# Expert layer: all up products, then all down products summed in PSUM, with the last 128 tokens served by gathered rows

**Profile.** The page is one execution under the profiler, slowest core; times in us unless marked ns, Lnnn a source line. Parts: engine busy times, 40 slices in busy tenths (PEclk is TensorE's granted clock), DMA queues, the critical chain, the costliest instruction groups (busy, mean ns, idle before and its releaser), DMA issues. The chain is left out here.

```text
span 2918.3 us, 45983 instructions
## 1 busy us (share of the span) xinstructions
PE 2877.5 (99%) x17046; PEld 2337.1 (80%) x17046; DVE 1963.8 (67%) x3415; ACT 1167.7 (40%) x1721; POOL 375.3 (13%) x253
## 2 busy tenths in 40 slices
PE   9999999999999999999999999999999999999998
PEld 7656778877788888788888888777896888788887
DVE  4675379999655655577788776667545464577777
ACT  3356223346543343343444443524134352444344
POOL 0200045542333221000000000020320000000000
PEclk9999999999999999999999999999999999999999
DMA  4212324457756545244443344232002233223332
GB/s 146 89 44 65 109 94 130 135 200 293 288 201 216 191 161 187 80 130 129 127 132 115 98 132 142 88 95 70 10 3 94 91 119 116 72 73 101 100 96 79
DMA packets 107072, 353.15 MB, mean 121 GB/s; under 512 B 11681, under 2 KB 12705, under 8 KB 105410
## 3 DMA queue, kind: packets, MB, share of 16 engines
q1 hardware_dynamic: 106946, 351.42, 36.4%
HBM read 298.95 MB, written 52.43 MB: 120 GB/s over the span
## 5 line engine op out<-in xcount | busy, mean ns | idle before, releaser
L156 ACT ACTIVATE weights_hi<-weights_raw 128x1024 fp32r<-128x1024 f32 x426 | 445.8, 1052 | 494.6 <-PE psum L198 242.3
L198 PE MATMUL psum<-act_hi,weights_hi 128*128 128x512 f32 x1592 | 632.1, 397 | 4.9 <-PEq L1335 1.7
L198 PE MATMUL psum<-act_hi,weights_lo 128*128 128x512 f32 x1592 | 628.8, 395 | 0.0
L198 PE MATMUL psum<-act_lo,weights_hi 128*128 128x512 f32 x1592 | 628.8, 395 | 0.0
L164 DVE TENSOR_TENSOR weights_lo<-weights_raw,weights_hi 128x1024 fp32r<-128x1024 f32 x333 | 420.5, 1268 | 103.2 <-ACT weights_hi L156 102.9
L198 PEld LDWEIGHTS psum<-act_hi,weights_hi 128*128 128x128 f32 x1592 | 298.5, 187 | 81.2 <-issue 8.8
L198 PEld LDWEIGHTS psum<-act_hi,weights_lo 128*128 128x128 f32 x1592 | 298.4, 187 | 73.0
L198 PEld LDWEIGHTS psum<-act_lo,weights_hi 128*128 128x128 f32 x1592 | 298.5, 187 | 72.7 <-issue 1.2
L184 PE MATMUL psum<-inner_hi,weights_hi 128*128 128x512 f32 x688 | 271.8, 395 | 0.0
L184 PE MATMUL psum<-inner_lo,weights_hi 128*128 128x512 f32 x688 | 271.8, 395 | 0.0
L184 PE MATMUL psum<-inner_hi,weights_lo 128*128 128x512 f32 x688 | 271.8, 395 | 0.0
(11 more groups left out here) (507 smaller groups left out, 5883.0 us busy)
## 6 DMA issues: line engine op xcount, KB each, us to landing
weights_raw<-in_u_experts SPq DMA_DIRECT2D x256, 512.0 KB, 3.7
gates_dram<-gates_stage SPq DMA_DIRECT2D x8, 4096.0 KB, 12.2
gates_of_group<-gates_dram SPq DMA_DIRECT2D x16, 2048.0 KB, 11.6
weights_raw<-in_u_mlp SPq DMA_DIRECT2D x64, 512.0 KB, 3.6
ups_dram<-up_products SPq DMA_DIRECT2D x64, 256.0 KB, 2.2
up_group<-ups_dram SPq DMA_DIRECT2D x8, 2048.0 KB, 8.9
weights_raw<-in_u_in SPq DMA_DIRECT2D x24, 512.0 KB, 4.2
weights_raw<-in_u_merge SPq DMA_DIRECT2D x24, 512.0 KB, 3.6
```

Source lines behind the costliest of these rows:

```text
L156: self.nc.scalar.activation(self.hi[slot][:, :, :], self.raw[:, slot, :].rearrange("p (c n) -> p c n", c=C), ACT.Copy).then_inc(self.hi_re ...
L198: mm = self.nc.tensor.matmul(out, w[slot][:, c, :], a[:, j, 0:tokens], start=first and n == 1, stop=last and n == 3 * len(chunks))
```

**Starting point.**

- median of 3 runs: 2921.73 us (2920.3 to 2923.72)
- span of the profiled execution: 2918.3 us
- TensorE (PE) busy: 2877.5 us, 99%
- weight loads (PEld): 2337.1 us, 80%
- VectorE (DVE): 1963.8 us, 67%
- ScalarE (ACT): 1167.7 us, 40%
- GpSimd (POOL): 375.3 us, 13%
- DMA: 353.15 MB, mean 121 GB/s

**Task.**

```python
def peer_ffn(xn, w_query, sub_keys, expert_down, expert_up):
...
        q = (xb @ w_query).reshape(tb, PEER_HEADS, 2, PEER_KEY_DIM // 2)
        s = jnp.einsum('thpd,hpnd->thpn', q, sub_keys).astype(jnp.float32)
        top_s, top_i = lax.top_k(s, PEER_TOPK)
...
        best_s, pos = lax.top_k(cand_s, PEER_TOPK)
        eid = jnp.take_along_axis(cand_i, pos, axis=-1)
        gate = jax.nn.softmax(best_s, axis=-1)
        u = jnp.take(expert_down, eid, axis=0)
        act = jax.nn.gelu(jnp.einsum('thkd,td->thk', u, xb).astype(jnp.float32), approximate=False)
        v = jnp.take(expert_up, eid, axis=0)
        return jnp.einsum('thk,thkd->td', (gate * act).astype(v.dtype), v)
```

**Patch.** All 128 up units come first: 40 beside the choice of experts, 12 in the gate loop, 4 behind it and 72 in the new block; their products pass through Gelu on the way out of PSUM and are stored to DRAM. The 128 down units then run without Strassen and without adding into x in between: eight PSUM banks accumulate over all 16 groups, and x takes them once, in the last group. Down products and dense gates cover only 384 tokens. For the last 128 tokens, GpSimd fetches the 128 picked activations and the 128 picked value rows per token by indirect DMA (one DMA per pick, 128 tokens each), VectorE sums the rows weighted by gate and activation, and eight matmuls against the identity put the sum into the free 128 columns of the banks. The rows come from a copy of the values laid out by expert in DRAM, which 128 plain DMAs make during the kernel in pieces of 512 bytes. Gating of the early groups moves to the down stage. Tiles of the stage are placed by hand, and some semaphores are reused.

```diff
--- before.py
+++ after.py
-GBLOCKS = T // GT
+DENSE = TT - 1
+DT = DENSE * P
+GBLOCKS = DT // GT
+UPS = EXPERT_GROUPS * C
 UP_TILE = C + 2
-UP_DENSE = 2 * C
+UP_DENSE = 4 * DENSE
 UP_TAIL = C // 2
-UP_FIRST = C // 2
-GROUPS_AHEAD = (TT * UP_TILE + UP_DENSE + UP_TAIL + UP_FIRST) // C
+LATE = UPS - TT * UP_TILE - UP_DENSE - UP_TAIL
+LATE_GROUPS = LATE // C
+RAW_GROUPS = EXPERT_GROUPS - LATE_GROUPS
+GROUPS_AHEAD = EXPERT_GROUPS
+LAST_GROUP = EXPERT_GROUPS - 1
+ROWS = 7
+ACT_PARTS = [0, 32, 64, PICKS]
+SLOT_UNITS = range(C + C // 2, LAST_GROUP * C)
...
+        values_dram = nc.dram_tensor("values_by_expert", [N_KEYS * N_KEYS, D], F32).ap()
+        class Values:
+
+            table = values_dram.rearrange("(a g j) (d n) -> g d a j n", g=EXPERT_GROUPS, j=C, n=P)
+            units = aps["u_experts"]
+            done = 0
+
+            @classmethod
+            def place_next(cls, sp):
+
+                if cls.done == UPS:
+                    return
+                g, d = divmod(cls.done, C)
+                sp.dma_start(cls.table[g, d], cls.units[UPS + cls.done].rearrange("a (j n) -> a j n", j=C)).then_inc(values_placed.sem, 16)
+                cls.done += 1
...
+                    if beside:
+                        beside(sp)
...
-                w.load_stage(sp, QUERY + RING)
+                w.load_stage(sp, QUERY + RING, Values.place_next)
...
+                    if k < C:
+                        act.wait_ge(up_scaled.sem, up_scaled.at(k + 1))
+                        nc.scalar.activation(up_hi[:, k, :], up_raw[:, k, :], ACT.Copy).then_inc(up_hi_ready.sem, 1)
...
+                    if k < C:
+                        nc.vector.scalar_tensor_tensor(up_raw[:, k, :], x[:, k, :], gains[:, 1, k:k + 1], rstd[:, :],
+                                                       ALU.mult, ALU.mult).then_inc(up_scaled.sem, 1)
+                    if 0 < k <= C:
+                        dve.wait_ge(up_hi_ready.sem, up_hi_ready.at(k))
+                        nc.vector.tensor_tensor(up_lo[:, k - 1, :], up_raw[:, k - 1, :], up_hi[:, k - 1, :].bitcast(F32), ALU.subtract)
...
-                weights.multiply(pe, None, k, None, psum[:, self.bank + k % 2, :], (act_hi, act_lo)).then_inc(weights.unit_done.sem, 1)
-
-            def copy(self, act, loop, k, per):
+                weights.multiply(pe, None, k, None, psum[:, self.bank + k % 2, :], (up_hi, up_lo)).then_inc(weights.unit_done.sem, 1)
+
+            def activate(self, act, loop, k, per):
                 turn = (self.first + k) // 2
                 act.wait_ge(weights.unit_done.sem, weights.done(k) if loop is None else loop * per + weights.done(k))
 
                 act.wait_ge(ups_stored[k % 2].sem, 16 * (turn + 1) if loop is None else loop * (16 * per // 2) + 16 * (turn + 1))
-                nc.scalar.activation(self.buffer[:, k % 2, :], psum[:, self.bank + k % 2, :], ACT.Copy).then_inc(up_copied.sem, 1)
+                nc.scalar.activation(self.buffer[:, k % 2, :], psum[:, self.bank + k % 2, :], ACT.Gelu).then_inc(up_copied.sem, 1)
...
-                with sp.Fori(0, T // LOOP_TOKENS) as i:
+                with sp.Fori(0, DT // LOOP_TOKENS) as i:
...
+                nc.vector.scalar_tensor_tensor(value_rows[:, :], picks[:, 0, :], float(N_KEYS), picks[:, 1, :], ALU.mult, ALU.add).then_inc(sparse_step.sem, 1)
+                nc.vector.scalar_tensor_tensor(places[:, 0, :], picks[:, 1, :], float(N_KEYS), picks[:, 0, :], ALU.mult, ALU.add).then_inc(sparse_step.sem, 1)
+                nc.vector.tensor_copy(sparse_gates[:, :], picks[:, 2, :]).then_inc(sparse_step.sem, 1)
+                dve.wait_ge(sparse_step.sem, sparse_step.at(3))
+                nc.vector.tensor_scalar(act_places[:, :], places[:, 0, :], float(T), token_places[:, 0:1], ALU.mult, ALU.add).then_inc(sparse_step.sem, 1)
+                dve.wait_ge(sparse_step.sem, sparse_step.at(4))
+                dve.wait_ge(picks_copied.sem, DENSE)
...
+        def slots_in(n):
+
+            if n not in SLOT_UNITS:
+                return []
+            k, units = n - SLOT_UNITS[0], len(SLOT_UNITS)
+            return list(range(PICKS * k // units, PICKS * (k + 1) // units))
...
+                    def load(k):
+                        dram, index = w.source(w.u0 + k + RING)
+                        w.load(sp, k + RING, (w.u0 + k) % RING, dram, index)
+
+                    def load_gates(g):
+                        n = gate_place(g)
+                        sp.dma_start(gate_tiles[n][:, :, :], gates_of(g)).then_inc(gates_loaded[n].sem, 16)
+
+                    def load_group(g):
+                        for s in ups_stored:
+                            sp.wait_ge(s.sem, 16 * ((g + 1) * C // 2 + 1))
+                        sp.dma_start(group[g % 2][:, :, :], ups_dram[g * C:(g + 1) * C, :, 0:DT].rearrange("c p t -> p c t")).then_inc(group_loaded[g % 2].sem, 16)
+                    load_gates(RAW_GROUPS)
+                    load_gates(RAW_GROUPS + 1)
+                    load_group(0)
+                    for k in range(LATE):
+                        i, c = divmod(k, C)
+                        if c == 0 and i:
+                            load_gates(RAW_GROUPS + i + 1 if i + 1 < LATE_GROUPS else 0)
+                        load(k)
+                        sp.wait_ge(ups_gated.sem, ups_gated.at(k + 1))
+                        late.store(sp, None, k, None)
+                        Values.place_next(sp)
+                    for g in range(EXPERT_GROUPS):
+                        for d in range(C):
+                            load(LATE + g * C + d)
+                            if g == 0 and d == 0:
+                                load_gates(1)
+                                sp.wait_ge(w.unit_done.sem, w.done(LATE - 1))
+                                load_group(1)
+                            if d == 1 and g + 2 < EXPERT_GROUPS:
+                                sp.wait_ge(inner_lo_ready.sem, inner_lo_ready.at((g + 1) * C))
+                                if gated_later(g + 2):
+                                    load_gates(g + 2)
+                                load_group(g + 2)
+                    sp.wait_ge(w.unit_done.sem, w.done(LATE + UPS - 1))
+                    following.load(sp)
+                    following.sync(sp)
+                    def down(i, g, d, first=False, last=False):
+                        for c in range(C):
+                            if d == 0:
+                                pe.wait_ge(inner_lo_ready.sem, i * (2 * C) + inner_lo_ready.at(g * C + c + 1) if i is not None else inner_lo_ready.at(g * C + c + 1))
+                            mm = multiply(i, g, d, c, first, last)
+                        mm.then_inc(w.unit_done.sem, 1)
+
+                    def multiply(i, g, d, c, first, last):
+                        if i is not None:
+                            return w.multiply_chunk(pe, i, LATE + g * C + d, 2 * C, psum[:, d, 0:DT], inner[g % 2], c, first, last)
+                        return w.multiply_chunk(pe, 0, LATE + g * C + d, 0, psum[:, d, 0:DT], inner[g % 2], c, first, last)
+                    with pe.Fori(0, LATE_GROUPS) as i:
+                        for k in range(C):
+                            late.free_bank(pe, i, k, C)
+                            w.multiply(pe, i, k, C, psum[:, late.bank + k % 2, :], (up_hi, up_lo)).then_inc(w.unit_done.sem, 1)
+                    for d in range(C):
+                        if d == late.bank:
+                            pe.wait_ge(up_copied.sem, UPS + 2)
+                        down(None, 0, d, first=True)
+                    with pe.Fori(0, (EXPERT_GROUPS - 2) // 2) as i:
+                        for g in (1, 2):
+                            for d in range(C):
+                                down(i, g, d)
+                    pe.wait_ge(rows_read.sem, rows_read.at(PICKS))
+                    for c in range(C):
+                        nc.tensor.matmul(psum[:, c, DT:T], sparse_sum[:, c * P:(c + 1) * P], ident[:], start=False, stop=False)
+                    for d in range(C):
+                        down(None, LAST_GROUP, d, last=True)
+                    following.tensor(pe)
...
+                    for k in range(LATE):
+                        w.hi_step(act, None, k + w.AHEAD, None)
+                        for c in first_chunks(k):
+                            inner_hi_step(0, c)
+                        late.activate(act, None, k, None)
+                    for g in range(EXPERT_GROUPS):
                         for d in range(C):
-                            pe.wait_ge(out_free.sem, i * C + (base + d + 1))
-                            for c in range(C):
-                                if d == 0:
-                                    pe.wait_ge(ffn_lo.sem, i * C + (c + 1))
-                                mm = w.multiply_chunk(pe, i, first + d, C, psum[:, 4 + d % RING, :], (inner_hi, inner_lo), c)
-                                if d == C - 1 and c < C - 1:
```

(151 more changed lines are left out.)

693 lines of the change are left out of this document (258 added, 435 removed).

**Estimate beforehand.** TensorE, busy in 99 to 100% of the time where the change acts, sets the end: 2922 - 150 (down products) - 16 (gate loop) + 2 (transposes) + 13 (collisions) = 2771 us, range 2748 to 2840.

**Effect.** Run time went down by 4.7%.

The changed kernel takes 2783.33 us (median; 2782.81 to 2787.14) against 2921.32 us, a ratio of 0.9531 (95% interval 0.9518 to 0.9545): 138 us less. The forecast was 2771 us with a range of 2748 to 2840.

The account below looks back on a forecast made before the run.

Parts of the forecast that it names:

- the down products cover 384 tokens instead of 512: Down stage: 689 us of matmul starts before, 540 us after at 384 columns, taking off 150 us.
- The spacing at 384 columns: Down products: matmul starts estimated at 0.176 us, midway between 0.1179 us at 256 columns and 0.2333 us at 512.
- The gate loop: Gate-building loop: 32 steps fewer, of about 0.51 us each on eight small matmuls, save 16 us.
- The 128 up units cost the same: Up products: their 128 units were claimed to take as long as before, no change in time.
- The allowance for collisions, 13 us: Beside the down units: 13 us added for collisions, with VectorE's work tight and transfers at 310 to 370 GB/s.
- VectorE has too much work in a unit: Down stage: VectorE must fit 3.8 us of work into a unit of 4.21 us, called tight.
- The fear of transfers: Down stage: weights, gathered rows, groups and gates need some 310 to 370 GB/s, against 316 to 322 before.
- The strongest way to the other side: Down stage: at 3.5 us a gather GpSimd needs 760 us, TensorE waits 305 us, about 3063 us; slower 0.14.
- The rival: Down stage: GpSimd issues gathers too slowly, at 3.5 us instead of 2.1 us each, TensorE waits; slower 0.14.
- the transposes: End of the down stage: transposing the gathered sum into PSUM adds about 2 us.

**Why the prediction was right, and which of its steps missed.**

**Main cause: the down products cover 384 tokens instead of 512.** The kernel is bound by TensorE, and its time followed the spacing of matmul starts. Before, 2064 plain down matmuls of 512 columns at 0.2333 us and 1764 Strassen matmuls of 256 columns at 0.1179 us made 689 us; after, 3072 of 384 columns at 0.1733 us make 532 us, 157 us less. With the down products of the changed kernel put back to 512 columns, and the gathers kept, it took 2927.0 us against 2921 us before and 2783 us with the change: the new order of the work gives nothing by itself. Without Strassen, 128 down units at 512 columns and 0.2287 us are 703 us of starts, 14 us more than before; the savings named below only make up for that and for the new waits.

**The spacing at 384 columns** was taken midway between those at 256 and 512, 0.176 us. It measured 0.1733 us, 8 us less over the stage. The operands begin at better addresses, see below: moved by 32 bytes they started 0.177 us apart, so midway was about right for the addresses that it was read from.

**The gate loop**, six blocks of tokens instead of eight, was forecast to save 16 us. From its first matmul to its end it takes some 157 us before and 120 us after, of which 22 us are four up units that moved out: about 15 us saved. In front of it TensorE now waits 4.8 us for VectorE, which was not in the sum. VectorE has more to prepare there, but that alone does not make the wait: with the operands moved by 32 bytes and the same work it was absent, and in the kernel before, with its operands moved to multiples of 64 bytes and none of that work, TensorE waited 4.8 us ahead of the loop too. In the changed kernel TensorE is there 2 us earlier than with the operands moved, as its up products start closer together, and VectorE 2.6 us later, for a reason that was not tried.

**"The 128 up units cost the same" was wrong, by 13 us to the good.** The matmuls of 116 of them start 0.2287 us apart instead of 0.2333, because their operands happen to begin on multiples of 64 bytes. Moving the up and down operands by 32 bytes in the changed kernel brought 0.2333 us back and cost 12.9 us in all, though the wider spacings of both come to 24 us, since waits elsewhere got shorter. In the kernel before, moving nearly all tiles by 32 bytes, with the work unchanged, took it from 2921 to 2877.8 us. So a part of the measured gain belongs to the addresses and not to the algorithm; against that aligned kernel the change is worth 94 us, with most of the changed kernel's own other operands still unaligned.

**The allowance for collisions, 13 us, was the step that was sized wrong, and its reason missed the main part.** The down stage loses 35 us: 24.6 us of waits of TensorE and some 10 us that its starts lose while the granted clock is at half behind the longer ones. The prediction feared that VectorE has too much work in a unit and that transfers fill the DMA engines. VectorE is busy in 71 of 110 us in the worst stretch (1340 to 1450 us). Cutting each gathered row from 4 KB to 1 KB lowered the DMA share there from 0.81 to 0.55 and left the time at 2781.2 us. What limits is the number of gathers that GpSimd can issue: with two gathers of activations between two rows, it issues a row every 4.5 us where VectorE is to add one every 3.5 us. VectorE works in order, stands in front of the missing row, and the weight split behind it comes late for TensorE. With 96 of the 128 activation gathers left out, the waits for rows went, and the kernel took 2762.6 us, 21 us less: 18 us in the down stage and 5 us behind the expert layer, less 3 us ahead of it. The fear of transfers was not empty: in that kernel 5.6 us of waits came where weights landed late (a median of 13.9 us against 4.4 us). The first wait of the stage, 7 us for the load of the second group, stays in both and was not tried by itself.

**The strongest way to the other side** was that gathers are too slow in GpSimd: 217 of them had 2.1 us each, and at 3.5 us TensorE would have waited 305 us and the change would have lost. A gather holds GpSimd for 0.94 to 1.4 us as a rule, with 0.3 us to the next. The average had room; the stretch in which three gathers serve each row had not. The rival's mechanism is the one that cost time, at less than a tenth of its price: 18 us.

Together: 157 + 15 + 13 us less, and 35 us in the down stage, 5 us at the gate loop, 2 us for the transposes and 6 us behind the expert layer more, make 137 us; the spans differ by 136.8 us. The 6 us are mostly a wait of TensorE for its own sequencer, 8.7 us against 3.4 us at one place behind the expert layer. With 96 gathers left out it was 3.8 us, and 8.7 us in every run that kept them, so it goes with the gathers; by what path is not shown. Forecast were 151 us. So the total came within some 13 us, in part by luck: two of its terms missed by 13 and 22 us in opposite directions.

**What to carry to other kernels.**

In a kernel that one engine bounds, price a change by the distance between starts of the shapes it uses, and check a stream of helpers by its densest stretch, not by its average: two gathers between rows were too many although GpSimd was busy in 21% of the span. An engine that works in order and serves both the bound engine and a slow source passes each delay of the source on; putting what may be late behind what is needed would be the thing to try, and no run here tried it. Look at the addresses of the matmul operands before and after a change that places tiles anew, or the gain is booked to the wrong cause.

**What the runs showed of the hardware that was not expected.**

- **The start address of a matmul's moving operand (the activations) changes its pace.** Float32r matmuls of 512 columns, at full clock and back to back, start 0.2333 us apart with operands at 32 beyond a multiple of 64 bytes, counted from the first tile, and 0.2267 to 0.2287 us apart on a multiple; what makes 0.2267 or 0.2287 was not tried. At 384 columns it is 0.177 against 0.1733 us, and 1764 Strassen matmuls of 256 columns gained nearly nothing, 208 against 207 us. The stationary weights did not move in these runs. Where nearly all such operands of the kernel before were moved, it took 1.5% less time. The Trainium skill, "SBUF — State Buffer", section "Operand start alignment", asks for a start at a multiple of the element size; both placements meet that, and the result is the same, but not the time.
- **An indirect DMA costs GpSimd by its number, not by its bytes.** A gather of 128 pieces held it for a mean of 1.22 us with 4 bytes a piece, 1.16 us with 4 KB, and 1.22 us with 1 KB. The Trainium skill, "DMA: Bandwidth & Descriptors", section "Anatomy of one DMA — SWDGE (gpsimd) path", calls the generation of descriptors small and variable. Here the time that a gather holds GpSimd set the pace of the rows; how much of it is that generation, no run shows.
- **Nearly full DMA engines held TensorE up in one stretch and not in another.** From 1500 to 1600 us of the changed kernel (first line) they are at 0.93 with 326 GB/s, and TensorE is busy in all of the 100 us. With 96 activation gathers left out (second line) they are at 0.94 with 341 GB/s from 1280 to 1340 us, and TensorE is idle for 5.6 us, as weights land late:

```profile
1500.00:1600.00 100.00, 100.00 (x579) 100.00 (x578) 74.59 (x77) 35.38 (x48) 31.42 (x28) 1.00 0.93 326
...
1280.00:1340.00 60.00, 54.36 (x307) 53.08 (x306) 40.83 (x49) 17.49 (x24) 15.83 (x14) 0.99 0.94 341
```
